# Sending token rows to experts: one-hot products on chip in place of a scatter to HBM and a load for each expert

## The chip, the cores and the metric

The kernel runs on one core of one Trainium2 chip. The metric is device time in microseconds (us). TensorE (PE) multiplies, VectorE (DVE) and ScalarE (ACT) work elementwise, GpSimd (POOL) does small things and indirect DMAs, SyncE (SP) issues DMAs. All weights lie in HBM, in float32.

## The reference, cut to what matters

Two layers, each a mixer (a gated delta rule in layer 0, latent attention in layer 1), then a mixture of experts, then a gated embedding. 512 tokens of 1024 numbers, 64 experts, each token goes to two of them, with width 256 inside an expert:

```
h = rms_norm(x, norm_ffn_g[i])
x = x + hierarchical_moe(h, moe_router_group[i], moe_router_expert[i],
                         moe_w_gate_up[i], moe_w_down[i])
...
gu = xb @ w_gate_up[e]
return (jax.nn.silu(gu[:, :MOE_FF]) * gu[:, MOE_FF:]) @ w_down[e]
```

One expert's weights are 2 MB (gate and up, 1024 by 512) and 1 MB (down, 256 by 1024), so a layer reads 192 MB of them whatever the tokens choose. The gain of the norm, `norm_ffn_g`, is applied where the rows have been transposed, with D on the partitions.

## The kernel before

The program is a row of stages, each a block in which every engine has its own list; at a block's end all engines meet. For each layer: mixer, `stage_norm`, `stage_route`, `stage_experts`, `stage_overflow`, `stage_combine`, `stage_norm`, `stage_ple`. There is no scheduler: the order on each engine is the order written, and semaphores count.

`stage_norm` scales the 512 rows of `g.x` by 1/rms into `g.xn` (four tiles of 128 rows; DVE does tiles 0 and 2, ACT tiles 1 and 3, lines L193 and L182), and PE transposes each tile in 8 pieces (L207), every piece the columns k, k+8, k+16, ... of the tile. It runs six times in the program.

`stage_route` makes the logits and, on DVE, a slot number for each token and choice: expert e owns slots 32e to 32e+31, and what does not fit goes to overflow blocks behind them. POOL then scatters the unscaled rows of `g.xn` with 8 indirect DMAs into `rows_in` (HBM), at these slots, and waits until they have landed. Slots that no token has must hold zeros: `zero_rows` writes them once, from the gated delta stage, 8 times 1.5 MB for `rows_in` and 8 times 0.5 MB for the overflow part of `rows_out`.

`stage_experts` goes over 64 experts in 16 passes of four. SP keeps a ring of four weight buffers (`w_ring`), plus a fifth buffer for the last expert alone. It issues on one queue, for expert b+4: gate/up weights when gate/up of expert b has been multiplied, down weights when down of expert b has, and then the 32 rows of expert b+4 (`big<-rows_in`, 128 KB, 32 partitions). On PE the order for expert b is: `rows` (8 transposes of 32 rows, L464 and L466), `down` of expert b-1 (a small product L491 that turns the hidden rows, then L498), `gate_up` of expert b (L480; four column groups of 32 work side by side). DVE applies the gain to the transposed rows (`xT`, L523), and makes silu(gate)*up with ACT (`sg` L554 on ACT; `um` L527 and `h` L532 on DVE); DVE copies the turned hidden rows (`hTe`, L537). ACT takes the result out (`y`, L558) and issues four stores of 32 KB to `rows_out`.

`stage_overflow` does the same for the blocks of 32 slots that overflow; there are none in layer 0 and one in layer 1. `stage_combine` gathers each token's two rows from `rows_out`.

Of the kernel before, what the change touches and what calls it, by code (L numbers as in the profile page):

```python
# [49 lines left out]
def make_shared(nc, ctx):  # L50
# [20 lines left out]
    g.iota_b = sb("iota_b", [P, OVER])  # L71
    g.gains = sb("gains", [P, 6, KD])
# [7 lines left out]
ZERO_ROWS = ROWS // 8  # L80
# [21 lines left out]
def stage_setup(nc, g, m, gd, a):  # L102

    step, small, xin = g.sem("setup_step"), g.sem("small_loaded"), g.sem("x_loaded")
    with nc.Block() as block:
# [12 lines left out]
        def _(pool):  # L118
# [25 lines left out]
            for q in range(2):  # L144
# [5 lines left out]
                           allow_small_or_imprecise_dtypes=True))  # L150
            done(pool.iota(g.iota_b[:, :], pattern=[[1, OVER]], base=0, channel_multiplier=0,
# [3 lines left out]
def square_sums(act, g, t, scratch, signal):  # L155

    act.activation(scratch[:, t * D:(t + 1) * D], g.x[:, t, :], ACT.Square, accum_out=g.ss[:, t:t + 1]).then_inc(signal, 1)


def stage_norm(nc, g, tag, gain, sync_work=None, summed=True):  # L160
# [6 lines left out]
    with nc.Block() as block:  # L167
# [4 lines left out]
        def _(act):  # L172
# [39 lines left out]
def moe_memory(nc, ctx, g):  # L212
# [19 lines left out]
    m.destf = sb("destf", [P, 2, T])  # L232
    m.dest = [sb(f"dest{k}_{t}", [P, 1], U32) for k in range(2) for t in range(T)]
# [3 lines left out]
    m.xT = [sb(f"xT{i}", [P, KD, SLOTS]) for i in range(2)]  # L237
# [5 lines left out]
    m.xs = [g.big[0:SLOTS, 4096 + D * i:4096 + D * (i + 1)] for i in range(NBUF)]  # L243
# [6 lines left out]
    m.xd = nc.dram_tensor("rows_in", [ROWS, D], F32, kind="Internal").ap()  # L250
# [5 lines left out]
    m.over_w, m.over_rows = ([g.sem(f"over{l}_{n}_loaded") for l in range(2)] for n in ("w", "rows"))  # L256
# [18 lines left out]
def stage_route(nc, g, m, a, layer):  # L275
# [5 lines left out]
    both, counted, rows = g.sem(tag + "_onehots"), g.sem(tag + "_counted"), g.sem(tag + "_dest")  # L281
    sent = g.sem(tag + "_rows_sent")
    with nc.Block() as block:
# [34 lines left out]
        def _(dve):  # L318
# [87 lines left out]
        @block.gpsimd  # L406
        def _(pool):
            for i in range(2 * T):
                pool.wait_ge(rows, i + 1)
                pool.indirect_dma_start(m.xd, bass.IndirectOffsetOnAxis(ap=m.dest[i][:, 0:1], axis=0),  # L410
                                        g.xn[:, i % T, :], None).then_inc(sent, 16)
            pool.wait_ge(sent, 16 * 2 * T)


def stage_experts(nc, g, m, a, layer):
# [4 lines left out]
    xs_in = [g.sem(f"{tag}_rows_in{i}") for i in range(NBUF)]  # L420
    names = "xt xT gu sg um h2 ht hT dn y".split()
    S = {n: g.sem(f"{tag}_{n}") for n in names}
    y_out = [g.sem(f"{tag}_y_out{i}") for i in range(2)]
    gcol = g.gains[:, 2 + layer, :].unsqueeze(2).to_broadcast([P, KD, SLOTS])
    PASSES = EXPERTS // NBUF

    with nc.Block() as block:
        @block.sync
        def _(sp):
            for i in range(NBUF):  # L430
                sp.dma_start(m.xs[i], m.xd[SLOTS * i:SLOTS * (i + 1), :]).then_inc(xs_in[i], 16)

            def load_turn(it, weights=NBUF):
                for i in range(NBUF):
                    last = NBUF * (it - 1) + i + 1
                    if i < weights:
                        sp.wait_ge(S["gu"], last)
                        load_expert(sp, m, a, layer, i, NBUF * it + i, loaded[i], (S["dn"], last))
                    else:
                        sp.wait_ge(S["dn"], last)  # L440
                    sp.dma_start(m.xs[i], m.xd[bass.ds(SLOTS * (NBUF * it + i), SLOTS), :]).then_inc(xs_in[i], 16)
# [11 lines left out]
        def _(pe):  # L453
            def buffer(it, i):

                return NBUF if i == NBUF - 1 and isinstance(it, int) and it == PASSES - 1 else i

            def rows(it, i):
                j = i % 2
                pe.wait_ge(xs_in[i], 16 * (it + 1))  # L460
                if not (isinstance(it, int) and it == 0 and i < 2):
                    pe.wait_ge(S["xT"], NBUF * it + i - 1)

                pe.matmul(g.bank[j][:, 0:SLOTS], m.xs[i][:, 0::KD], g.ident[0:SLOTS, 0:SLOTS], start=True, stop=True)  # L464
# [1673 lines left out]
```

## Time and profile before

| | us |
|---|---|
| median of 3 runs | 2622.18 |
| lowest and highest run | 2597.74, 2625.62 |
| profiled execution, its own time | 2628.38 |
| span from its first to its last instruction | 2626.7 |
| busy PE, DVE, ACT, POOL in it | 2123.4, 722.0, 503.3, 147.9 |

The mean granted TensorE clock of the profiled execution is 0.831 of full speed; a granted clock of 0.50 is the lower level, 1.2 GHz, and 1.00 the upper one, 2.4 GHz. A row of the timeline gives the start, the time from the first to the last of the merged instructions, the engine, line and operation, tiles and shapes, the count, and in square brackets the idle time before it with what ended it. A float32 matmul stands in the trace as two records, so a count of 64 is 32 matmuls in the code.

### The profile page before, as it was taken

What the parts mean: (1) busy time and instruction counts of PE and PEld (TensorE: products, weight loads), DVE (VectorE), ACT (ScalarE), POOL (GpSimd) and SP (SyncE); (2) the same over time, 40 slices, a digit from 0 to 9 for tenths busy, and PEclk for the clock granted to TensorE, in tenths of its full rate; (3) what the DMA queues carried; (4) which work ended last, traced back from release to release, by engine and by line L of the source; (5) the groups of instructions that cost most, each with busy time, mean ns of one, the idle gap of its engine ahead of it and who ended that gap; (6) DMA issues with size and microseconds to landing.
All of it is one profiled execution on the core that took longest, in us unless ns stands there. A gap on an engine that the chain in (4) does not pass through costs nothing. (4 is left out here: it accounts for less than half of the span.)

```text
span 2626.7 us, 43611 instructions
## 1 busy us (share of the span) xinstructions
PE 2123.4 (81%) x16471; PEld 1406.4 (54%) x16471; DVE 722.0 (27%) x1857; ACT 503.3 (19%) x1115; POOL 147.9 (6%) x174
## 2 busy tenths in 40 slices
PE   5999999995984777777777889999757777777767
PEld 4466666665434555555554455544445555555543
DVE  1555555553013111111112235540221111111122
ACT  3233333331111000000003323330200000000031
POOL 1111111111001000000001000000010000000010
PEclk8999999995997767777677999999966677677779
DMA  3733323322506999999984111113369999999831
GB/s 84 103 72 88 85 87 93 94 46 70 197 23 248 385 384 379 378 388 390 388 325 159 49 43 30 30 57 154 129 251 374 380 383 385 384 379 377 319 136 40
DMA packets 213675, 549.17 MB, mean 209 GB/s; under 512 B 69968, under 2 KB 149712, under 8 KB 196848
## 3 DMA queue, kind: packets, MB, share of 16 engines
q1 hardware_dynamic: 184240, 514.64, 55.5%
q10 hardware_dynamic: 24768, 16.94, 2.1%
q0 software_dynamic: 4608, 16.78, 1.7%
q8 instruction: 39, 0.64, 0.1%
q14 instruction: 20, 0.16, 0.0%
HBM read 502.51 MB, written 45.78 MB: 209 GB/s over the span
## 5 line engine op out<-in xcount | busy, mean ns | idle before, releaser
L480 PEld LDWEIGHTS bank<-w_ring,xT 128*32 128x32 f32 x8064 | 355.1, 159 | 72.9 <-issue 53.4
L480 PE MATMUL bank<-w_ring,xT 128*32 128x128 f32 x8064 | 387.3, 372 | 1.2 <-DVE xT L523 1.2
L1632 PE MATMUL bank<-hT,w_ring 128*128 128x512 f32 x768 | 343.6, 598 | 0.0
L464 PE MATMUL bank<-ident,big 32*128 32x32 f32 x256 | 85.1, 415 | 283.2 <-DMA big<-rows_in 283.2
L498 PE MATMUL bank<-w_ring,hTe 128*32 128x256 f32 x2016 | 230.4, 603 | 39.9 <-DVE hTe L537 39.9
L464 PEld LDWEIGHTS bank<-ident,big 32*128 32x128 f32 x256 | 70.0, 320 | 321.2 <-DMA big<-rows_in 257.2
L1286 PE MATMUL bank<-w_ring,big 128*128 128x512 f32 x512 | 224.1, 601 | 6.9 <-PEq L1555 5.9
L1632 PEld LDWEIGHTS bank<-hT,w_ring 128*128 128x128 f32 x768 | 142.9, 192 | 160.6 <-issue 159.9
L527 DVE TENSOR_TENSOR um<-bank,half 128x128 f32<-128x128 f32 x128 | 37.3, 291 | 614.9 <-ACT sg L554 614.9
L558 ACT ACTIVATE y<-bank 128x256 f32<-128x256 f32 x128 | 49.1, 383 | 712.4 <-PE bank L498 705.2
L1286 PEld LDWEIGHTS bank<-w_ring,big 128*128 128x128 f32 x512 | 98.5, 193 | 132.5 <-issue 132.5
L466 PEld LDWEIGHTS bank<-ident,big 32*128 32x128 f32 x896 | 132.8, 226 | 0.0
L498 PEld LDWEIGHTS bank<-w_ring,hTe 128*32 128x32 f32 x2016 | 71.8, 150 | 112.4 <-DVE hTe L537 61.2
L537 DVE COPY hTe<-bank 128x64 f32<-128x64 f32 x128 | 28.7, 224 | 337.5 <-PE bank L491 337.5
L466 PE MATMUL bank<-ident,big 32*128 32x32 f32 x896 | 118.4, 277 | 0.0
L762 PE MATMUL bank<-w_ring,hT 128*128 128x512 f32 x256 | 110.3, 593 | 3.0 <-PEq L167 3.0
L554 ACT ACTIVATE sg<-bank 128x64 f32<-128x64 f32 x128 | 28.6, 223 | 337.6 <-PE bank L480 325.5
L207 PE MATMUL bank<-ident,big 128*128 128x128 f32 x192 | 37.4, 384 | 59.4 <-DVE big L193 59.4
L696 POOL DMA_INDIRECT big<-rows_out,dest x16 | 18.9, 1183 | 1170.4 <-POOLq L591 1166.1
L762 PEld LDWEIGHTS bank<-w_ring,hT 128*128 128x128 f32 x256 | 48.5, 190 | 63.6 <-issue 63.6
L491 PE MATMUL bank<-sel,h 128*128 128x64 f32 x256 | 75.3, 389 | 5.9 <-DVE h L532 5.9
L1774 DVE SCALAR_TENSOR_TENSOR w_ring<-bank,gdn_conv_w_now,w_ring 128x511 f32<-128x511 f32 (+2 forms) x96 | 71.0, 746 | 25.4 <-ACT w_ring L1929 23.1
(303 smaller groups left out, 2423.3 us busy)
## 6 DMA issues: line engine op xcount, KB each, us to landing
w_ring<-in_moe_w_gate_up SPq DMA_DIRECT2D x127, 2048.0 KB, 20.0
w_ring<-in_moe_w_down SPq DMA_DIRECT2D x127, 1024.0 KB, 22.1
big<-rows_in SPq DMA_DIRECT2D x129, 128.0 KB, 22.1
rows_out<-y ACTq DMA_DIRECT2D x516, 32.0 KB, 6.6
w_ring<-in_gdn_w_in SPq DMA_DIRECT2D x16, 1024.0 KB, 6.7
rows_in<-rank SPq DMA_DIRECT2D x8, 1536.0 KB, 10.0
w_ring<-in_gdn_w_in SPq DMA_DIRECT2D x16, 512.0 KB, 4.8
w_ring<-in_ple_w_gate SPq DMA_DIRECT2D x2, 4096.0 KB, 12.9
```

The source lines that it names most:

```text
L207: last = pe.transpose(halves[t][h][:, k * P:(k + 1) * P], g.xn[:, t, KD // 2 * h + k::KD], g.ident[:, :])
L464: pe.matmul(g.bank[j][:, 0:SLOTS], m.xs[i][:, 0::KD], g.ident[0:SLOTS, 0:SLOTS], start=True, stop=True)
L466: last = pe.transpose(g.bank[j][:, SLOTS * k:SLOTS * (k + 1)], m.xs[i][:, k::KD], g.ident[0:SLOTS, 0:SLOTS])
L480: last = pe.matmul(g.bank[2 + j][32 * q:32 * q + 32, 0:P].rearrange("p (h c) -> p h c", h=2), m.xT[j][:, k, :], w[:, q], start=k == 0, sto ...
L491: pe.matmul(g.bank[4 + r][:, 0:2 * SLOTS], m.h2[r][:, :, :].rearrange("p h c -> p (h c)"), g.sel[:, :, :].rearrange("p i s -> p (i s)"), s ...
L498: last = pe.matmul(g.bank[6 + r][32 * q:32 * q + 32, 0:256], m.hTe[r][:, n, :], m.dn[j][:, n, 256 * q:256 * (q + 1)], start=n == 0, stop=n ...
L527: dve.tensor_tensor(m.um[j][:, :, :], g.bank[2 + j][:, 64:128].unsqueeze(1).to_broadcast([P, 2, 64]), g.half[:, :].unsqueeze(2).to_broadca ...
L558: act.activation(m.y[j][:, :], g.bank[6 + j][:, 0:256], ACT.Copy).then_inc(S["y"], 1)
L762: last = pe.matmul(g.bank[n % 3][:, :], g.hT[:, k, t * P:(t + 1) * P], s.wg[:, k, 512 * h:512 * (h + 1)], start=k == 0, stop=k == KD - 1)
L1286: last = pe.matmul(g.bank[2 * t + n][:, :], oT[:, k, t * P:(t + 1) * P], w[:, 512 * n:512 * (n + 1)], start=k == 0, stop=k == HEADS - 1)
L1632: last = pe.matmul(g.bank[PROJ[tile]][:, :], weights(tile)[:, k, :], g.hT[:, k, :], start=k == 0, stop=k == KD - 1)
L1774: dve.scalar_tensor_tensor(out=c[:, lag:], in0=src[:, 0:SEQ - lag], scalar=cw[:, CONV - 1 - lag:CONV - lag], in1=c[:, lag:], op0=ALU.mult, ...
```

## The change

Rows are no longer sent through HBM. `stage_norm` writes `g.xn` dealt: column q*8+k of x goes to place k*128+q, so that the eight pieces which PE transposes are each 128 numbers in a row; the read of x is now strided. `stage_route` copies the slot numbers once more (`destq`, DVE) and its scatter on POOL is gone. `zero_rows` fills only `rows_out`.

For each pass of four experts DVE makes a 0/1 matrix `sel` of 512 tokens by 128 slots (`select`: two compares, a sum, and the slot numbers lowered by 128 for the next pass). PE multiplies it with the normed rows: for each of 8 pieces k, 4 matmuls over the four token tiles with the piece as 128x128 weights and `sel` as the 128 moving columns, which gives the transposed rows of four experts at once, in two banks. DVE applies the gain in two instructions of 128x512 (`turned`). `xT`, `sel` and `sel1` lie where the loaded rows lay. The order on PE for an expert is now gate/up, a part of the next pass's dispatch (3, 2, 2 or 1 of the 8 pieces), down of the same expert. The first pass's dispatch stands whole ahead of the first expert. SP loads only weights in this stage. The overflow block is dispatched in the same way, with 32 slots. The loop now holds two passes.

```diff
@@ stage_norm @@
-                act.activation(g.xn[:, t, :], g.x[:, t, :], ACT.Copy, scale=g.rstd[:, t:t + 1]).then_inc(xn[t], 1)
+                act.activation(dealt(g.xn[:, t, :]), by_place(g.x[:, t, :]), ACT.Copy, scale=g.rstd[:, t:t + 1]).then_inc(xn[t], 1)
...
-                dve.tensor_scalar(g.xn[:, t, :], g.x[:, t, :], g.rstd[:, t:t + 1], None, ALU.mult).then_inc(xn[t], 1)
+                dve.tensor_scalar(dealt(g.xn[:, t, :]), by_place(g.x[:, t, :]), g.rstd[:, t:t + 1], None, ALU.mult).then_inc(xn[t], 1)
@@ zero_rows @@
-    rows = m.xd[bass.ds(ZERO_ROWS * n, ZERO_ROWS), :]
-    sp.dma_start(rows.rearrange("(p r) (a c) -> p (r a) c", p=P, a=4),
-                 m.zeros.unsqueeze(1).to_broadcast([P, 4 * ZERO_ROWS // P, 256])).then_inc(m.rows_zeroed, 16)
@@ stage_route @@
+            done(dve.tensor_copy(m.destq[:, :, :], m.destf[:, :, :]))
...
-        @block.gpsimd
-        def _(pool):
-            for i in range(2 * T):
-                pool.wait_ge(rows, i + 1)
-                pool.indirect_dma_start(m.xd, bass.IndirectOffsetOnAxis(ap=m.dest[i][:, 0:1], axis=0),
-                                        g.xn[:, i % T, :], None).then_inc(sent, 16)
-            pool.wait_ge(sent, 16 * 2 * T)
+def select(dve, m, slots, step, count, free=None):
+    iota = m.iota_s[:, 0:slots].unsqueeze(1).to_broadcast([P, T, slots])
+    def of(k):
+        return m.destq[:, k, :].unsqueeze(2).to_broadcast([P, T, slots])
+    if free:
+        dve.wait_ge(*free)
+    dve.tensor_tensor(m.sel[:, :, 0:slots], iota, of(0), ALU.is_equal).then_inc(step, 1)
+    dve.tensor_tensor(m.sel1[:, :, 0:slots], iota, of(1), ALU.is_equal).then_inc(step, 1)
+    dve.wait_ge(step, count + 2)
+    dve.tensor_tensor(m.sel[:, :, 0:slots], m.sel[:, :, 0:slots], m.sel1[:, :, 0:slots], ALU.add).then_inc(step, 1)
+    dve.tensor_scalar(m.destq[:, :, :], m.destq[:, :, :], -float(slots), None, ALU.add).then_inc(step, 1)
+    dve.wait_ge(step, count + 4)
@@ stage_experts, PE @@
-            def rows(it, i):
-                j = i % 2
-                pe.wait_ge(xs_in[i], 16 * (it + 1))
...
+            def dispatch(it, ks):
+                if 0 in ks:
+                    pe.wait_ge(S["sel"], 4 * it + 4)
+                for k in ks:
+                    if k % 4 == 0 and not is_int(it, 0):
+                        pe.wait_ge(S["xT"], 2 * (it - 1) + k // 4 + 1)
+                    for t in range(T):
+                        last = pe.matmul(g.bank[k // 4][:, P * (k % 4):P * (k % 4 + 1)], dealt(g.xn[:, t, :])[:, k, :], m.sel[:, t, :],
+                                         start=t == 0, stop=t == T - 1)
...
-            def turn(it):
+            def turn(it, side):
                 for i in range(NBUF):
-                    rows(it, i)
-                    if not (isinstance(it, int) and it == 0 and i == 0):
-                        down(it, i)
-                    gate_up(it, i)
+                    gate_up(it, side, i)
+                    if not is_int(it, PASSES - 1):
+                        dispatch(it + 1, ((0, 1, 2), (3, 4), (5, 6), (7,))[i])
+                    down(it, i)
@@ stage_experts, DVE @@
+                if i in (1, 3) and not is_int(it, PASSES - 1):
+                    turned(it + 1, 1 - side, i // 2)
...
+                if i == 3 and not is_int(it, PASSES - 1) and not is_int(it, PASSES - 2):
+                    select(dve, m, P, S["sel"], 4 * (it + 2), (S["xt"], 2 * it + 4))
```

On PE, in the loop over the passes, one expert stood thus before (L464 and L466 the 8 transposes, L491 and L498 down of the expert before, L480 gate/up):

```order
L464 MATMUL bank<-ident,big 128x32
L466 MATMUL bank<-ident,big 128x32 x7
L491 MATMUL bank<-sel,h_0 128x64
L498 MATMUL bank<-w_ring,hTe 32x256 x8
L473 REGISTER_ALU
L480 MATMUL bank<-w_ring,xT 32x128 x32
```

Now the first expert of a pass and the start of the second stand thus (L499 gate/up, L483 the dispatch of the next pass, L509 and L516 down of the same expert):

```order
L499 MATMUL bank<-w_ring,big 32x128 x32
...
L483 MATMUL bank<-big 128x128 x12
L506 REGISTER_ALU
L509 MATMUL bank<-sel,h_0 128x64
L516 MATMUL bank<-w_ring,hTe 32x256 x8
L499 MATMUL bank<-w_ring,big 32x128 x32
L483 MATMUL bank<-big 128x128 x8
```

What moved: 8 small transposes ahead of each expert's down have become 12, 8, 8 and 4 full matmuls behind each expert's gate/up, and an expert's down now follows its own gate/up.

On SP, one expert of the loop before, and the same place now:

```order
L269 DMA w_ring<-in_moe_w_gate_up 128x4096
L272 ISA [waits gd_diag_in]
L272 DMA w_ring<-in_moe_w_down 128x2x1024
L441 ISA
L441 DMA big<-rows_in 32x1024
```

```order
L279 DMA w_ring<-in_moe_w_gate_up 128x4096
L282 ISA [waits gd_k_beta]
L282 DMA w_ring<-in_moe_w_down 128x2x1024
L456 REGISTER_ALU
```

The names of the semaphores in these rows are those of the first owner of the semaphore. The row load is gone; nothing else on the queue changes.

On DVE, the last part of a pass in the loop now (L542 the gain on four pieces, L567 `hTe`, then `select`); before, a pass had four of `xT<-bank,gains 128x256` and nothing like `select`:

```order
L542 TENSOR_TENSOR big<-bank,gains 128x512
L567 COPY hTe<-bank 128x64
L427 ISA
L428 TENSOR_TENSOR big<-iota_s,dest_now 128x512
L429 TENSOR_TENSOR big<-iota_s,dest_now 128x512
L430 ISA
L431 TENSOR_TENSOR big<-big 128x512
L432 TENSOR_SCALAR dest_now<-dest_now 128x8
```

The compares for the pass after next stand behind the last copy of a pass and ahead of the next pass's first `um`.

## Rows read from the trace of the kernel before

**Rows 1.** Windows: stretch, its length, busy time of each engine, granted clock, DMA share, GB/s.

```profile
856.00:1366.00 510.00, 384.14 (x5267) 296.12 (x5262) 67.92 (x229) 34.96 (x115) 0.00 (x0) 0.71 1.02 384
1370.00:1374.00 4.00, 3.69 (x43) 2.44 (x46) 0.59 (x2) 0.38 (x1) 0.00 (x0) 0.50 0.19 75
...
1962.00:2472.00 510.00, 378.08 (x5098) 290.54 (x5096) 66.53 (x224) 33.97 (x112) 0.00 (x0) 0.70 1.01 378
...
789.00:799.00 10.00, 8.36 (x66) 8.20 (x64) 2.08 (x3) 4.29 (x16) 0.00 (x0) 0.88 1.00 418
```

**Rows 2.** DMA issues: count, KB each, median us to landing.

```profile
big<-rows_in SPq DMA_DIRECT2D x129, 128.0 KB, 22.1
rows_in<-rank SPq DMA_DIRECT2D x8, 1536.0 KB, 10.0
```

**Rows 3.** Timeline of PE, layer 0, the experts near the end.

```profile
1368.65 0.68 PE L464 MATMUL bank<-ident,big 32*128 32x32 f32 x2 [2.82 <-DMA big<-rows_in]
...
1370.01 0.69 PE L491 MATMUL bank<-sel,h 128*128 128x64 f32 x2
...
1371.02 1.93 PE L498 MATMUL bank<-w_ring,hTe 128*32 128x256 f32 x16 [0.32 <-DVE hTe L537]
...
1372.73 3.03 PE L480 MATMUL bank<-w_ring,xT 128*32 128x128 f32 x64
...
1377.32 0.66 PE L464 MATMUL bank<-ident,big 32*128 32x32 f32 x2 [1.57 <-DMA big<-rows_in]
...
1381.39 3.64 PE L480 MATMUL bank<-w_ring,xT 128*32 128x128 f32 x64
```

**Rows 4.** Timeline of PE, layer 0, the second expert, while its weights were there.

```profile
844.39 0.43 PE L491 MATMUL bank<-sel,h 128*128 128x64 f32 x2
...
845.14 1.07 PE L498 MATMUL bank<-w_ring,hTe 128*32 128x256 f32 x16 [0.32 <-DVE hTe L537]
...
846.03 1.93 PE L480 MATMUL bank<-w_ring,xT 128*32 128x128 f32 x64
...
847.89 0.66 PE L464 MATMUL bank<-ident,big 32*128 32x32 f32 x2
```

**Rows 5.** Timeline, layer 0, from the routing's end to the first expert.

```profile
824.94 0.14 DVE L404 TENSOR_SCALAR tbl<-cs 1x1 int32<-1x1 f32 x1
...
839.95 3.18 PE L480 MATMUL bank<-w_ring,xT 128*32 128x128 f32 x64 [0.61 <-DVE xT L523]
...
843.33 0.37 SPq L269 DMA_DIRECT2D w_ring<-in_moe_w_gate_up  x1
```

**Rows 6.** Timeline, layer 1: its first weight load, and its last wait for rows.

```profile
1939.61 0.36 SPq L269 DMA_DIRECT2D w_ring<-in_moe_w_gate_up  x1
...
2484.57 0.68 PE L464 MATMUL bank<-ident,big 32*128 32x32 f32 x2 [3.20 <-DMA big<-rows_in]
```

**Rows 7.** Timeline of PE, layer 0, the last expert.

```profile
1387.94 1.93 PE L480 MATMUL bank<-hT,xT 128*32 128x128 f32 x64
...
1392.49 1.94 PE L498 MATMUL bank<-last_down,hTe 128*32 128x256 f32 x16 [0.32 <-DVE hTe L537]
```

**Rows 8.** Timeline of PE: dense 128x128x128 matmuls of the mixer, transposes of the norm.

```profile
150.28 1.95 PE L1642 MATMUL bank<-w_ring 128*128 128x128 f32 x16
...
786.83 5.88 PE L207 MATMUL bank<-ident,big 128*128 128x128 f32 x32 [7.11 <-DVE big L193]
```

**Rows 9.** Timeline of PE, layer 1, rows of the overflow block.

```profile
2506.76 4.00 PE L605 MATMUL bank<-ident,big 32*128 32x32 f32 x16 [5.13 <-issue]
```

**Rows 10.** DVE groups: busy time, mean ns; then one row of the timeline.

```profile
L785 DVE TENSOR_TENSOR big<-w_ring,big 128x512 f32<-128x512 f32 x16 | 11.1, 693 | 94.2 <-ACT big L772 94.2
...
L193 DVE TENSOR_SCALAR big<-x_res,rstd 128x1024 f32<-128x1024 f32 x12 | 8.5, 750 | 52.0 <-ACT rstd L179 52.0
...
L1801 DVE COPY gdn_diag_turned<-gdn_diag 64x256 f32<-64x256 f32 x8 | 3.0, 370 | 0.3
...
803.89 0.61 DVE L350 TENSOR_REDUCE r_ing<-rank_tmp 128x32 f32<-128x256 f32 x1
```

More of the change, by code:

```diff
@@ L150, in _ @@
                            allow_small_or_imprecise_dtypes=True))
+            done(pool.iota(g.iota_s[:, :], pattern=[[1, P]], base=0, channel_multiplier=0,
+                           allow_small_or_imprecise_dtypes=True))
             done(pool.iota(g.iota_b[:, :], pattern=[[1, OVER]], base=0, channel_multiplier=0,
@@ L236, in moe_memory @@
     m.tbl = sb("tbl", [1, OVER + 1], I32)
-    m.xT = [sb(f"xT{i}", [P, KD, SLOTS]) for i in range(2)]
+    free = g.big[:, 4096:8192]
+    m.xT = [free[:, 1024 * i:1024 * (i + 1)].rearrange("p (k s) -> p k s", k=KD) for i in range(2)]
+    m.sel = free[:, 2048:2560].rearrange("p (t s) -> p t s", t=T)
+    m.sel1 = free[:, 2560:3072].rearrange("p (t s) -> p t s", t=T)
+    m.destq = sb("dest_now", [P, 2, T])
     m.sg = [sb(f"sg{i}", [P, 64]) for i in range(2)]
@@ L255, in moe_memory @@
     m.ple_in = [g.sem(f"ple{l}_p_loaded") for l in range(2)]
-    m.over_w, m.over_rows = ([g.sem(f"over{l}_{n}_loaded") for l in range(2)] for n in ("w", "rows"))
+    m.over_w = [g.sem(f"over{l}_w_loaded") for l in range(2)]
     return m
@@ L280, in stage_route @@
     vs, ex_in, ex = g.sem(tag + "_step"), g.sem(tag + "_exp_in"), g.sem(tag + "_exp")
-    both, counted, rows = g.sem(tag + "_onehots"), g.sem(tag + "_counted"), g.sem(tag + "_dest")
-    sent = g.sem(tag + "_rows_sent")
+    both, counted = g.sem(tag + "_onehots"), g.sem(tag + "_counted")
     with nc.Block() as block:
@@ L419, in stage_experts, with is_int @@
     loaded = m.loaded[layer]
-    xs_in = [g.sem(f"{tag}_rows_in{i}") for i in range(NBUF)]
-    names = "xt xT gu sg um h2 ht hT dn y".split()
+    names = "sel xt xT gu sg um h2 ht hT dn y".split()
     S = {n: g.sem(f"{tag}_{n}") for n in names}
     y_out = [g.sem(f"{tag}_y_out{i}") for i in range(2)]
-    gcol = g.gains[:, 2 + layer, :].unsqueeze(2).to_broadcast([P, KD, SLOTS])
+    gcol = g.gains[:, 2 + layer, :]
     PASSES = EXPERTS // NBUF
+    def is_int(v, n):
+        return isinstance(v, int) and v == n
     with nc.Block() as block:
@@ L429, in _ @@
         def _(sp):
-            for i in range(NBUF):
-                sp.dma_start(m.xs[i], m.xd[SLOTS * i:SLOTS * (i + 1), :]).then_inc(xs_in[i], 16)
             def load_turn(it, weights=NBUF):
-                for i in range(NBUF):
+                for i in range(weights):
                     last = NBUF * (it - 1) + i + 1
[L436 to L441, printed above, removed]
+                    sp.wait_ge(S["gu"], last)
+                    load_expert(sp, m, a, layer, i, NBUF * it + i, loaded[i], (S["dn"], last))
             with sp.Fori(1, PASSES - 1) as it:
@@ L602, in _ @@
             with pe.If(n > 0), pe.Fori(0, n) as it:
-                pe.wait_ge(m.over_rows[layer], 16 * (it + 1))
+                pe.wait_ge(S["sel"], 4 * it + 4)
                 for k in range(KD):
-                    last = pe.matmul(g.bank[0][:, SLOTS * k:SLOTS * (k + 1)], m.xs[0][:, k::KD],
-                                     g.ident[0:SLOTS, 0:SLOTS], start=True, stop=True)
+                    for t in range(T):
+                        last = pe.matmul(g.bank[0][:, SLOTS * k:SLOTS * (k + 1)], dealt(g.xn[:, t, :])[:, k, :], m.sel[:, t, 0:SLOTS],
+                                         start=t == 0, stop=t == T - 1)
                 last.then_inc(S["xt"], 1)
```

92 lines of the change are left out of this document (52 added, 40 removed).

## Prediction

> **What bounds the kernel now.** I read the windows first, since shares of the whole span mix stages. In both expert stages the DMA engines are full: share 1.02 and 1.01 over 510 us each, at 384 and 378 GB/s, with PE busy 75% at a granted clock of 0.71 and 0.70 [rows 1]. The timeline then says who waits: PE idles 2.82 and 1.57 us ahead of its transposes until rows land, which queue behind the weights (22.1 us from issue to landing) [rows 2, 3]. So the stage is set by DMA, and the reader should ask of this change what it does to the bytes on the queue, and only then what it does to PE. Two edges are not DMA's: the lead-in, from the routing's last DVE step at 825.1 to the first weight load of the stage at 843.33 [rows 5], and the tail, from the last wait for rows at 1377.32 [rows 3] to the end of the last down at 1394.43 [rows 7].
>
> The DMA-bound part runs in layer 0 from 843.33 to 1377.32, 534.0 us, and in layer 1 from 1939.61 to 2484.57, 545.0 us [rows 3, 5, 6]. It holds 59 experts' loads, 9.05 and 9.24 us each. The mean engine is done earlier (share 0.19 in 1370 to 1374 [rows 1], while PE still waits for rows), so the slowest DMA engines end the stage, and I take the whole stretch as theirs.
>
> **Bytes off the queue.** An expert moves 3072 KB of weights, 128 KB of rows in and 128 KB out. Rows in are 128 of 3328, 3.85%. Of 534.0 and 545.0 us that is 20.5 and 21.0: **-41.5 us**. No row shows this queue without rows. Bounds: nothing at all, if the slowest engine is slow for another reason; and the other way, the pure weight loads of the norm and router ran at 418 GB/s against 384 [rows 1]: 3200 KB (3.28 MB) at 418 is 7.84 us against 8.87 for the present 3.41 MB at 384, 1.03 us times 118, -121 us. I take the share by bytes, since the mean rate in rows 1 already has all three kinds in it.
>
> The Trainium skill (SBUF — State Buffer, "Door 1: The DMA port swizzle") says that a transfer which touches partitions 0 to 31 reaches 8 of 16 ports and has half the asymptotic rate; by it the rows, which land on 32 partitions, cost about twice their bytes, and their removal would give -83 instead of -41.5. The second rival below is this mechanism, priced from rows.
>
> **PE work in the loop.** Off: 8 small transposes per expert. On: 16 records of 128x128x128 per expert on average (24, 16, 16, 8). Dense ones at full clock stand at (1.95 - 0.27)/15 = 0.11 us each [rows 8], so 1.8 us; at the lower clock I scale by gate/up's 3.64 to 1.93 [rows 3, 4], 0.21, so 3.4 us. The period without any DMA wait is then, at full clock, 1.86 (gate/up, start to start) + 1.8 + 0.75 (L491 to L498) + 0.89 (L498 to L480) = **5.3 us** [rows 4]; at the lower clock 3.64 + 3.4 + 1.01 + 1.71 = **9.8 us** [rows 3]. DMA will need 9.05 - 0.35 = 8.7. PE is covered if its mean granted clock is above about 0.58 (85% of the time at 9.8 pace and 15% at 5.3 give one expert in 8.7 us). It is 0.70 now with 25% idle, and more work should not lower it. So this costs 0. The wait of down for `h` lies beside the dispatch part, 0.9 us or more: in rows 7 it is what is left of the 4.55 us between the two starts after 1.93 and 0.75, 1.9 us, where ACT comes late from its stores; 1.1 is my estimate where it doesn't.
>
> DVE gets `select` (three of 128x512 at 0.69 [rows 10] and a small one, about 2.4 us per pass) and two gains of 0.69 in place of four smaller ones: it is busy 68 of 510 us [rows 1], and `select` stands where the next `um` is at least a down and a gate/up away (2.8 us). Cost 0; without that cover, each us that it is late would be a us per four experts on PE, which still has slack.
>
> **Lead-in.** The scatter, its landing, the first row load and 8 transposes go. In their place, after 825.1: 0.5 for the added copy and the change of block (an estimate with no row of its own; within 1 us it moves nothing), `select` 2.4, so PE starts at 828.0. The first dispatch is 64 records after an idle: the norm's 32 transposes, also after an idle, took 5.88 us, and 32 more at 0.11 are 3.5 [rows 8], so 9.4, to 837.4; gain 0.85; gate/up starts at 838.3 (before 839.95) and, since the clock has risen by then, takes 1.93 instead of 3.18; the first load goes out at 840.5 instead of 843.33 [rows 4, 5]: -2.8 us, in both layers **-5.6**. Bounds: all at full clock -5.1, all at the lower clock +2.8, per layer.
>
> **Tail.** Before, after the last landing: 17.1 us. Now the last pass has no dispatch, and down 61 is done while the weights of 62 land: gate/up of 62 to its down 5.9 (3.64 at the lower clock, plus `h`'s wait of 1.1 and 1.01, a bit more where ACT is late), 1.71, then 4.55 and 1.94 as in rows 7: 14.1. That is -3.0 per layer, **-6.0**. Bounds -4 and 0 per layer.
>
> **Overflow block in layer 1.** 16 records of 4.00 us [rows 9] become a small `select` (1.1) and 64 records, 9.4 as above; gate/up behind it is then at full clock, -1.7: **+4.8** (+3 to +11).
>
> **Norms.** DVE reads x with a stride of 8 numbers. It takes 750 ns for 128x1024, fast for its size; a copy that reads with a stride of 16 numbers took 370 ns for 256 [rows 10], which scales to about 1.0 us; the reduction with a stride of 8 took 0.61 for 256, which scales to 2.0. PE waits for tile 0 alone (tiles 1 to 3 have 1.5 us or more of transposes ahead of them), so +0.25 to +1.3 per norm; I take +0.5, nearer the copy, which is of the same kind: **+3.0** for six (1.5 to 7.8). ACT's tiles have the cover of tile 0. The same section's page of the Trainium skill (SBUF — State Buffer, "Door 1: The DMA port swizzle", its note on cachelines) speaks against this edit: fp32 may be strided for free up to 4 numbers, and each access to a new 16-byte line pays. That would be the upper end, +7.8 and not +3.0.
>
> **Zero fill.** 8 issues of 1.5 MB leave SP's queue in the delta stage [rows 2]. They stand last in an iteration, behind weights wanted two iterations on, and no engine waits for them: 0. POOL's wait for the scatter held nothing else. One more iota in the setup lies under SP's first issues: 0.
>
> **Sum.** -5.6 - 41.5 - 6.0 + 4.8 + 3.0 = -45.3. On the profiled execution's own 2628.4: 2583.1. The median of the runs is 0.24% lower, so **2577 us**, 1.7% faster. About 1% is what a measurement of this kernel can tell from no change.
>
> **Rivals.**
> 1. PE becomes the bound (slower). Place: the loop over passes. If the clock stays at its lower level under the new pattern, an expert takes 9.8 us against 9.05 and 9.24: +44 and +33 us on 59 experts each. With lead-in, tail, overflow and norms (-3.8) that is +73, about 2695. It decides when the mean granted clock falls below 0.58. For it: down's first rows run at the lower clock after every wait, and waits of 1 us for `h` now stand in the middle of an expert's work. Against it: gate/up of 3.03 us in rows 3 shows the clock rising within an expert's work, and with no wait for DMA it stays up (rows 4).
> 2. Rows on 32 partitions cost DMA more than their bytes: at twice, -83 in place of -41.5, 2536. For it: 418 GB/s of pure weights against 384. Against: 128 KB out per expert stays, in 1 KB pieces, and may be what lowers the rate.
> 3. The rows were hidden anyway: the slowest DMA engine is held by something else, or the queue's rate falls with the bytes. Only the edges are left: -3.8, 2618, no measurable change. That the change doesn't do what it says is excluded, as the row load is off SP's list.
>
> **How the numbers follow.** Forecast 0.60 (own range 2550 to 2603: bounds of norms, lead-in, overflow and clock), rival 1 0.12, rival 2 0.15, rival 3 0.13. The range leaves out rival 1 beyond its start and the far end of rival 2: 2525 to 2628. Faster by over 1% (below 2596): most of the forecast and rival 2, 0.69; within 1%: rival 3 and the rest of the forecast, 0.20; slower: 0.11.
>
> **What would show it.** In the windows of the expert stages: the DMA share stays at 1.0, GB/s near 384, and the distance from the first weight load to the last expert's wait shrinks from 534 to about 513 us. PE's wait in the loop is then for weights, ahead of gate/up, 0.5 to 3 us each. If PE waits for nothing and DMA's share is below 0.95, rival 1 holds; if GB/s rises above 400, rival 2; if the distance stays, rival 3. The first gate/up should start 13 us after the routing ends, the norm's DVE rows should be near 1.0 us. The prediction is wrong above all if the granted clock in the loop is not what it is now.

## The result, and the profile after

The changed kernel takes 2474.7 us (median of 4 executions, 2472.6 to 2481.9) against 2613.3 us for the kernel before on the same chip: ratio 0.946, 95% interval 0.942 to 0.950. That is 5.4% faster. Another series of runs of the same kernel gave 0.950 (0.947 to 0.953). The forecast was 2577 us, with a range down to 2525: right in sign, with far too small a gain. The profiled executions are 2626.7 us (span before) and 2470.8 us (after), 155.9 us apart. The kernel below with the norm in x's order was profiled in an execution of 2536 us, over 1.5% above its fastest, so its time is that of the other three, and its profile is read for single instructions and waits.

The windows of the two expert stages come first. The columns are those of [rows 1].

```profile
856.00:1290.00 434.00, 327.00 (x5532) 267.79 (x5522) 88.15 (x251) 34.57 (x114) 0.00 (x0) 0.91 1.02 423
1876.00:2290.00 414.00, 313.39 (x5292) 258.17 (x5284) 85.71 (x243) 32.97 (x109) 0.00 (x0) 0.90 1.02 422
```

The DMA engines are as full as before (1.02), but they move 423 and 422 GB/s where they moved 384 and 378 [rows 1]. A queue that is as full at a higher rate has cheaper bytes, not only fewer of them. PE's granted clock is 0.91 and 0.90 where it was 0.71 and 0.70. The waits of PE, in total, times and longest:

```profile
PE bank L499 <- DMA w_ring<-in_moe_w_down: 159.2, 88, 3.8
```

PE still waits for DMA, now for weights and ahead of gate/up. So the stage is DMA's, before and after. Its edges, in layer 0 from the routing's end on (timeline, several engines), answer to [rows 4, 5]:

```profile
819.31 0.14 DVE L416 TENSOR_SCALAR tbl<-cs 1x1 int32<-1x1 f32 x1
...
820.00 0.69 DVE L428 TENSOR_TENSOR big<-iota_s,dest_now 128x512 f32<-128x512 f32 x1 [0.55 <-PEq L292]
...
822.16 9.47 PE L483 MATMUL bank<-big 128*128 128x128 f32 x64 [15.86 <-DVE dest_now L432]
832.50 1.96 PE L499 MATMUL bank<-w_ring,big 128*32 128x128 f32 x64 [0.88 <-DVE big L542]
...
834.67 0.36 SPq L279 DMA_DIRECT2D w_ring<-in_moe_w_gate_up  x1
...
838.74 1.93 PE L499 MATMUL bank<-w_ring,big 128*32 128x128 f32 x64
840.60 2.05 PE L483 MATMUL bank<-big 128*128 128x128 f32 x16
842.49 0.33 PE L509 MATMUL bank<-sel,h 128*128 128x64 f32 x2
843.14 1.07 PE L516 MATMUL bank<-w_ring,hTe 128*32 128x256 f32 x16 [0.32 <-DVE hTe L567]
844.03 1.93 PE L499 MATMUL bank<-w_ring,big 128*32 128x128 f32 x64
```

From 838.74 to 844.03 one expert takes 5.3 us with its share of the dispatch. The last wait for weights and the last expert of layer 0, and the first load and last wait of layer 1, answer to [rows 3, 6, 7]:

```profile
1298.17 3.29 PE L499 MATMUL bank<-w_ring,big 128*32 128x128 f32 x64 [1.05 <-DMA w_ring<-in_moe_w_down]
...
1308.72 1.07 PE L516 MATMUL bank<-last_down,hTe 128*32 128x256 f32 x16 [0.32 <-DVE hTe L567]
...
1855.68 0.35 SPq L279 DMA_DIRECT2D w_ring<-in_moe_w_gate_up  x1
...
2321.33 3.49 PE L499 MATMUL bank<-w_ring,big 128*32 128x128 f32 x64 [2.25 <-DMA w_ring<-in_moe_w_down]
```

From the first load to the last wait it is 463.5 us in layer 0 (before 534.0) and 465.7 in layer 1 (before 545.0 [rows 6]): 149.8 us of the 155.9 went here, 7.86 and 7.89 us per expert instead of 9.05 and 9.24.

The overflow block (PE, layer 1) answers to [rows 9], and the norms' groups (DVE, then ACT) to [rows 10]:

```profile
2341.16 13.86 PE L641 MATMUL bank<-big 128*128 128x32 f32 x64 [5.87 <-DVE dest_now L432]
2355.63 3.62 PE L649 MATMUL bank<-w_ring,big 128*32 128x128 f32 x64 [0.61 <-DVE big L669]
```

```profile
L200 DVE TENSOR_SCALAR big<-x_res,rstd 128x1024 f32<-128x1024 f32 x12 | 13.4, 1157 | 53.4 <-ACT rstd L186 53.4
...
L189 ACT ACTIVATE big<-x_res,rstd 128x1024 f32<-128x1024 f32 x12 | 25.5, 2175 | 0.2
```

### The profile page after: what moved, and what is told of

Same layout as the page of the kernel before. It is cut to its first block and busy times, and to the rows that moved or that the text cites. A ratio compares the mean times of both kernels' runs of the same rounds, so it can differ in the third digit from the quotient of the medians.

```text
span 2470.8 us, 45054 instructions
## 1 busy us (share of the span) xinstructions
PE 2028.3 (82%) x17415; PEld 1369.8 (55%) x17415; DVE 781.0 (32%) x1927; ACT 513.8 (21%) x1115; POOL 130.1 (5%) x159
## 5 line engine op out<-in xcount | busy, mean ns | idle before, releaser
L499 PE MATMUL bank<-w_ring,big 128*32 128x128 f32 x8064 | 300.0, 311 | 171.7 <-DMA w_ring<-in_moe_w_down 159.2
L499 PEld LDWEIGHTS bank<-w_ring,big 128*32 128x32 f32 x8064 | 262.2, 125 | 224.7 <-DMA w_ring<-in_moe_w_down 144.8
L483 PE MATMUL bank<-big 128*128 128x128 f32 x2048 | 283.0, 296 | 31.7 <-DVE dest_now L432 31.7
L483 PEld LDWEIGHTS bank<-big 128*128 128x128 f32 x2048 | 259.7, 206 | 61.0 <-DVE dest_now L432 32.5
L516 PE MATMUL bank<-w_ring,hTe 128*32 128x256 f32 x2016 | 136.6, 389 | 46.4 <-DVE hTe L567 46.4
L516 PEld LDWEIGHTS bank<-w_ring,hTe 128*32 128x32 f32 x2016 | 53.0, 110 | 86.0 <-DVE hTe L567 63.8
L1335 DVE TENSOR_TENSOR x_res<-bank,x_res 128x512 f32<-128x512 f32 x16 | 11.1, 691 | 222.1 <-PE bank L1323 222.1
L214 PEld LDWEIGHTS bank<-ident,big 128*128 128x128 f32 x192 | 34.8, 204 | 65.0 <-DVE big L200 65.0
L1740 PE MATMUL bank<-w_ring 128*128 128x64 f32 x384 | 51.6, 285 | 22.7 <-DVE w_ring L1590 22.7
L1740 PEld LDWEIGHTS bank<-w_ring 128*128 128x128 f32 x384 | 50.6, 206 | 26.9 <-DVE w_ring L1590 23.4
```

The costliest lines, as they stand in the source:

```text
L214: last = pe.transpose(halves[t][h][:, k * P:(k + 1) * P], dealt(g.xn[:, t, :])[:, KD // 2 * h + k, :], g.ident[:, :])
L483: last = pe.matmul(g.bank[k // 4][:, P * (k % 4):P * (k % 4 + 1)], dealt(g.xn[:, t, :])[:, k, :], m.sel[:, t, :], start=t == 0, stop=t == ...
L499: last = pe.matmul(g.bank[2 + j][32 * q:32 * q + 32, 0:P].rearrange("p (h c) -> p h c", h=2), m.xT[side][:, k, SLOTS * i:SLOTS * (i + 1)], ...
L516: last = pe.matmul(g.bank[6 + r][32 * q:32 * q + 32, 0:256], m.hTe[r][:, n, :], m.dn[j][:, n, 256 * q:256 * (q + 1)], start=n == 0, stop=n ...
L1740: last = pe.matmul(g.bank[2 + i][:, 64 * t:64 * (t + 1)].rearrange("p (n c) -> p n c", c=1 << lv), s.A[i][:, t, :], odd(s.TT[i], lv, t), s ...
```

## Experiments

Where a run is said to add a load, it is built from the changed kernel. "Per expert" is the stretch from a stage's first weight load to the start of PE's gate/up for the last expert loaded in the stage (in the kernel before, to its rows; in most runs this is PE's last wait for DMA), divided by 59; GB/s is that of a window of 400 to 460 us inside the stage of layer 0 (kernel before: 510 us). Code is cut at the lines with three dots.

| kernel | median us | ratio to before, 95% | per expert, layer 0 | GB/s |
|---|---|---|---|---|
| before | 2612 to 2619 | 1 | 9.05 | 384 |
| changed | 2474.7 | 0.946 (0.942 to 0.950) | 7.86 | 423 |
| changed, second series | 2482.4 | 0.950 (0.947 to 0.953) | 7.89 | 422 |
| + 32 x 4 KB, partitions 0 to 31 | 2630.1 | 1.004 (1.002 to 1.006) | 9.16 | 381 |
| + 64 x 2 KB, partitions 0 to 63 | 2628.4 | 1.003 (1.001 to 1.006) | 9.25 | 375 |
| + 64 x 2 KB, partitions 32 to 95 | 2518.1 | 0.962 (0.956 to 0.967) | 8.24 | 421 |
| + 32 x 4 KB, every fourth partition | 2520.6 | 0.961 (0.958 to 0.964) | 8.21 | 422 |
| + 128 x 1 KB, all partitions | 2524.9 | 0.964 (0.961 to 0.967) | 8.25 | 420 |
| + 16 x 4 KB, partitions 0 to 15 | 2548.6 | 0.974 (0.969 to 0.980) | 8.45 | 405 |
| rows through DRAM, loaded by pass | 2505.9 | 0.957 (0.952 to 0.962) | 8.14 | 423 |
| norm in x's order | 2500.3 | 0.956 (0.951 to 0.961) | 8.18 | 409 |
| overflow dispatched early | 2472.2 | 0.947 (0.944 to 0.950) | 7.86 | 423 |
| one store per expert | 2470.8 | 0.946 (0.943 to 0.949) | 7.87 | 423 |

### Give the row load back, to 32 partitions

The theory after the result: what cost so much was not the rows' bytes but where they landed. The load goes where the old one stood on SP's list, and nothing reads it.

```diff
+            def extra(it, i):
+                if not is_int(it, 0):
+                    sp.wait_ge(ex_in[i], 16 * it)
+                sp.dma_start(m.ex[i][0:SLOTS, :], a["x"][0][bass.ds(SLOTS * it, SLOTS), :]).then_inc(ex_in[i], 16)
...
             def load_turn(it, weights=NBUF):
-                for i in range(weights):
+                for i in range(NBUF):
...
+                    extra(it, i)
```

> The changed kernel, with 128 KB of extra rows loaded per expert behind its down weights, where the kernel before loaded its rows: 32 pieces of 4 KB to partitions 0 to 31, taken from the input x, never read. It computes what the changed kernel does. Theory A (the landing on 32 partitions slows the whole queue): nearly all of the surprise comes back, 1.0 to 1.15 us per expert times 118, +118 to +136 on 2475, so 2593 to 2611, with 384 to 390 GB/s in the expert stages. Theory B (only bytes count in this queue, and the old rate came from something else): 131072 bytes at 423 GB/s are 0.31 us, times 118 +37, 2512, at 423 GB/s. Theory C (it was the source, an internal tensor in DRAM): as B, since this source is an input.

Measured: 2630.1 us, 155 more than the changed kernel, so theory A has the direction and falls short in size (118 to 136), and the run is even 0.4% over the kernel before. Windows of its stages:

```profile
900.00:1360.00 460.00, 311.65 (x4950) 254.60 (x4938) 80.45 (x227) 30.54 (x101) 0.00 (x0) 0.84 1.02 381
...
1980.00:2460.00 480.00, 333.89 (x5186) 273.89 (x5186) 84.88 (x238) 31.75 (x105) 0.00 (x0) 0.84 1.02 380
```

The rate is back at 381 with the DMA share unchanged. The source here is an input and not an internal tensor, so theory C falls; theory B falls with it. This one load, 4% more bytes, takes back the whole of the change's gain.

### The same bytes elsewhere in SBUF

Two runs, each beside the one before:

```diff
-                sp.dma_start(m.ex[i][0:SLOTS, :], a["x"][0][bass.ds(SLOTS * it, SLOTS), :]).then_inc(ex_in[i], 16)
+                sp.dma_start(m.ex[i][0:P:4, :], a["x"][0][bass.ds(SLOTS * it, SLOTS), :]).then_inc(ex_in[i], 16)
...
-                sp.dma_start(m.ex[i][0:SLOTS, :], a["x"][0][bass.ds(SLOTS * it, SLOTS), :]).then_inc(ex_in[i], 16)
+                sp.dma_start(m.ex[i][:, 0:256], a["x"][0][bass.ds(SLOTS * it, SLOTS), :].rearrange("r (b c) -> (r b) c", b=4)).then_inc(ex_in[i], 16)
```

> As e1, the same 32 pieces of 4 KB, but landing on partitions 0, 4, 8 and so on up to 124. Theory A (which partitions a load lands on): +37, 2512, at 423 GB/s, since all of SBUF's ports take part. Theory D (any small load among the large ones disturbs the queue, by its number or by its pieces): as e1, +118 to +136.

> As e1, the same 128 KB per expert, as 128 pieces of 1 KB on all 128 partitions. Theory A: +37, 2512. Theory D: as e1, or more, as there are four times the pieces.

Measured: 2520.6 and 2524.9 us. Window of the spread rows, layer 0:

```profile
856.00:1310.00 454.00, 333.61 (x5602) 273.17 (x5606) 90.50 (x256) 35.06 (x115) 0.00 (x0) 0.90 1.02 422
```

422 GB/s: the load now costs its bytes, 8.21 - 7.86 = 0.35 us per expert (128 of 3200 KB are 4%, 0.31 us). With the same 32 pieces on partitions 0 to 31 it costs 9.16 - 7.86 = 1.30. Nothing differs but the partitions, so theory D (small loads as such) falls. Pieces of 1 KB cost no more than pieces of 4 KB within what these intervals tell.

### Number of partitions, or which

```diff
+                sp.dma_start(m.ex[i][0:64, 0:512], a["x"][0][bass.ds(SLOTS * it, SLOTS), :].rearrange("r (b c) -> (r b) c", b=2)).then_inc(ex_in[i], 16)
...
+                sp.dma_start(m.ex[i][32:96, 0:512], a["x"][0][bass.ds(SLOTS * it, SLOTS), :].rearrange("r (b c) -> (r b) c", b=2)).then_inc(ex_in[i], 16)
```

> As the run that added 32 pieces of 4 KB to partitions 0 to 31 (2630), the same 128 KB per expert, as 64 pieces of 2 KB to partitions 0 to 63. Theory P (ports of SBUF: partitions 32 to 63 share the ports of 0 to 31, as the Trainium skill's page SBUF - State Buffer, Door 1: The DMA port swizzle, has it): as that run, 2615 to 2635. Theory N (what counts is the number of partitions or of pieces): between, 2560 to 2575 if the cost goes with the inverse of the number of partitions, from 2630 at 32 and 2525 at 128.

> The same 64 pieces of 2 KB, to partitions 32 to 95. Theory P: 32 to 63 and 64 to 95 have different ports, 16 in all, so as the spread rows, 2515 to 2530. Theory N: as partitions 0 to 63, 2560 to 2575.

Two runs with one shape, 64 pieces of 2 KB, that differ by a shift of 32 partitions. Windows of each, the first to 0 to 63, the second to 32 to 95:

```profile
900.00:1300.00 400.00, 272.89 (x4246) 223.57 (x4244) 70.63 (x198) 26.25 (x87) 0.00 (x0) 0.83 1.02 375
```

```profile
900.00:1300.00 400.00, 288.67 (x4802) 236.57 (x4802) 77.56 (x219) 29.72 (x98) 0.00 (x0) 0.89 1.02 421
```

2628.4 against 2518.1 us. Twice the partitions help nothing as long as they are 0 to 63, and a shift by 32 takes the whole excess away. The number of partitions is not what counts. The Trainium skill (SBUF — State Buffer, "Door 1: The DMA port swizzle") gives a map of SBUF's partitions onto 16 ports: partitions 0 to 63 reach no more than the 8 ports of 0 to 31, and 64 to 127 the other 8; so 32 to 95, or every fourth of 128, reach all 16. The traces agree in these five placements: 381 and 375 GB/s for the two with 8 ports by the map, 420 to 422 for the three with 16. The ports themselves are not seen in a trace.

The trace also holds the time of every packet, and it tells who pays. Means from 900 to 1290 us, in ns; the 2 KB packets are the added rows, the others are gate/up weights, down weights and stores, which are the same in both runs:

| run | gate/up, 16 KB | down, 4 KB | store, 1 KB | added rows, 2 KB |
|---|---|---|---|---|
| rows on 0 to 63 | 702 | 175 | 48 | 97 |
| rows on 32 to 95 | 614 | 160 | 46 | 84 |

With 128, 256, 128 and 64 such packets per expert over 16 DMA engines, the differences make 0.70 + 0.24 + 0.02 + 0.05 = 1.01 us per expert, and 9.25 - 8.24 = 1.01 was measured. So only a twentieth of this difference lies in the rows' own packets; the rest is that the weights' packets in the same queue take longer. The same 16 KB packets took 675 ns in the kernel before, 612 in the changed one, 688 with rows on 0 to 31 and 613 with spread rows.

### Half the bytes, on half the partitions

```diff
+                sp.dma_start(m.ex[i][0:16, :], a["x"][0][bass.ds(16 * it, 16), :]).then_inc(ex_in[i], 16)
```

> As the run with 32 pieces of 4 KB on partitions 0 to 31, but 16 pieces of 4 KB on partitions 0 to 15: half the bytes, the same bytes for each port that is touched. If the fullest port sets the price: as with 32 rows, +155, 2630. If each byte that lands badly has the same price: half of it, +78, 2552. By bytes alone: +20, 2495.

Measured 2548.6 us, +74:

```profile
900.00:1300.00 400.00, 284.49 (x4704) 232.49 (x4704) 76.80 (x216) 29.20 (x96) 0.00 (x0) 0.89 1.02 405
```

About half of the price (+155) for half of the bytes: as far as these two points tell, each byte that lands badly has its price. The theory of the fullest port, which would give 2630, falls.

### Before's way through DRAM, with another landing

The converse: scatter, zero fill and norm of the kernel before, but one row load per pass of four experts, to 128 partitions. The diff is against the kernel before; the order on PE is the changed kernel's.

```diff
-    m.xs = [g.big[0:SLOTS, 4096 + D * i:4096 + D * (i + 1)] for i in range(NBUF)]
+    m.xs = [free[:, 2048 + D * i:2048 + D * (i + 1)] for i in range(2)]
...
-                    sp.dma_start(m.xs[i], m.xd[bass.ds(SLOTS * (NBUF * it + i), SLOTS), :]).then_inc(xs_in[i], 16)
+                sp.dma_start(m.xs[side], m.xd[bass.ds(P * it, P), :]).then_inc(xs_in[side], 16)
...
-                    last = pe.transpose(g.bank[j][:, SLOTS * k:SLOTS * (k + 1)], m.xs[i][:, k::KD],
-                                        g.ident[0:SLOTS, 0:SLOTS])
+                    last = pe.transpose(g.bank[k // 4][:, P * (k % 4):P * (k % 4 + 1)], m.xs[side][:, k::KD], g.ident[:, :])
```

> The rows go through DRAM as in the kernel before (norm in the order of x, scatter, zero fill), but the load is one of 512 KB per pass of four experts, onto all 128 partitions, and TensorE turns it with 8 transposes of 128 by 128 per pass; the rest is the changed kernel's. The bytes per expert are those of the kernel before. Theory A (the landing on 32 partitions was the cost): the stage runs at 420 GB/s, +46 on the changed kernel for the bytes as in the spread run, lead-in +6, overflow block -11, norms -2: 2505 to 2525, ratio to the kernel before about 0.96. Theory D (rows through DRAM or small loads as such): near the kernel before, 2600.

Measured 2505.9 us, ratio 0.957, just as theory A has it. Window, layer 0:

```profile
856.00:1310.00 454.00, 301.72 (x4821) 212.24 (x4819) 62.62 (x203) 35.28 (x116) 0.00 (x0) 0.76 1.02 423
```

423 GB/s with all of the old bytes in the queue, and 8.14 us per expert, 0.28 over the changed kernel for the bytes. The granted clock is 0.76 here, and it was 0.84 in the run with rows on 0 to 31 at 381 GB/s. So some four fifths of the change's gain (4.3 of 5.0 to 5.4%) are to be had without any dispatch on TensorE, and a higher clock of PE is not what made the queue faster.

### The norm in x's order

The norm stores its rows in the order of x (ACT's tiles likewise), and PE reads them with the stride, in the norm's transposes too.

```diff
-                dve.tensor_scalar(dealt(g.xn[:, t, :]), by_place(g.x[:, t, :]), g.rstd[:, t:t + 1], None, ALU.mult).then_inc(xn[t], 1)
+                dve.tensor_scalar(g.xn[:, t, :], g.x[:, t, :], g.rstd[:, t:t + 1], None, ALU.mult).then_inc(xn[t], 1)
...
-                        last = pe.matmul(g.bank[k // 4][:, P * (k % 4):P * (k % 4 + 1)], dealt(g.xn[:, t, :])[:, k, :], m.sel[:, t, :],
+                        last = pe.matmul(g.bank[k // 4][:, P * (k % 4):P * (k % 4 + 1)], g.xn[:, t, k::KD], m.sel[:, t, :],
```

> The changed kernel with the norm's rows stored in the order of x again, and TensorE reading them with a stride of 8 numbers in the transposes and in the dispatch products. Theory: the norms' DVE rows fall from 1.1 to 0.75 us and ACT's from 2.1 to 1.14, each norm is 0.4 to 1 us shorter, -3 to -6 in all, about 2470, and the dispatch products cost what they did, since they lie under DMA. Rival: TensorE's strided read makes the first dispatch of each layer and the overflow block longer by more than the norms give, 2476 to 2480.

Measured 2500 us (2495, 2500 and 2519): 18 to 26 slower than the two series of the changed kernel, where I expected 4 faster. The interval of its ratio, 0.951 to 0.961, lies above that of the first series and touches that of the second (0.947 to 0.953). Its timeline of PE, layer 0, in the loop, then its window:

```profile
962.74 1.93 PE L499 MATMUL bank<-w_ring,big 128*32 128x128 f32 x64
...
968.57 1.94 PE L499 MATMUL bank<-w_ring,big 128*32 128x128 f32 x64
970.44 5.97 PE L483 MATMUL bank<-big 128*128 128x128 f32 x24
976.25 0.33 PE L509 MATMUL bank<-sel,h 128*128 128x64 f32 x2
976.90 1.07 PE L516 MATMUL bank<-w_ring,hTe 128*32 128x256 f32 x16 [0.32 <-DVE hTe L567]
977.79 1.93 PE L499 MATMUL bank<-w_ring,big 128*32 128x128 f32 x64
979.65 4.08 PE L483 MATMUL bank<-big 128*128 128x128 f32 x16
```

```profile
856.00:1310.00 454.00, 409.22 (x5628) 367.11 (x5631) 92.43 (x257) 34.83 (x115) 0.00 (x0) 0.97 1.00 409
```

16 records of the dispatch (8 products) take 4.08 us where they took 2.05: here the norm's rows are the stationary operand, and a stationary operand read with a stride of 8 numbers loads slower. The groups of the weight load say by how much, with the stride and then without:

```profile
L483 PEld LDWEIGHTS bank<-big 128*128 128x128 f32 x919 | 223.2, 334 | 11.7 <-issue 11.7
```

```profile
L483 PEld LDWEIGHTS bank<-big 128*128 128x128 f32 x896 | 111.8, 203 | 13.7 <-issue 13.7
```

From gate/up to gate/up it is 5.8 us with 8 records, 9.2 with 24 and 7.3 with 16, so four experts take 5.8 + 9.2 + 7.3 + 7.3 = 29.6 us of PE, 7.4 each even at a clock of 0.97, against DMA's 7.9. What gate/up waited for from 856 to 1310 us is this, in total, times and longest:

```profile
PE bank L499 <- issue: 20.9, 4, 7.1
```

Not one wait for weights: in this execution PE sets the pace of the stage. The two pairs of waits stand in the middle of a gate/up, the profile names nothing that ended them, and each pair puts PE back by 13 us (1022.07 to 1050.28 us holds what takes 15.0 elsewhere). At 7.4 against 7.9 PE gains some 0.4 us on DMA with each expert, and four experts' weights lie ready at the start, so after 13 us lost it does not come up to DMA again within the stage; this is worked out and was not tried. The changed kernel has one pair in its two stages, in layer 1 (10.7 us), and three in its second profile, and its stretches are longer by some 2 us for each: with 5.3 us of work in 7.9, PE makes up for them. What these waits are stays open, and so does how many of them the three faster executions had. Plain to see are the first dispatches of the two layers, 15.55 and 15.54 us instead of 9.47 and 9.10, 12.5 us in all; how the rest divides stays open. The dealt storage, which I had costed as a loss of 3 us, is worth some 20.

### A second profile, the overflow block, the stores

> The changed kernel itself, for a second profile beside the others of this call. 2475 within 0.3%. If the 6.5 us by which its stages ahead of the first FFN norm were shorter than before belong to the change, the profile shows the norm's weight loads at 776 again; if they are a thing of one run, at 776 to 784, as in the other kernels.

Measured 2482.4 us. The weight load of the first FFN norm, in the first profile of the changed kernel and in this one (before: 782.86):

```profile
776.40 0.33 SPq L279 DMA_DIRECT2D w_ring<-in_moe_w_gate_up  x1
```

```profile
782.44 0.33 SPq L279 DMA_DIRECT2D w_ring<-in_moe_w_gate_up  x1
```

The 6.5 us ahead of it are not the change's; the zero fill cost nothing that shows. Between its two series the changed kernel differs by 0.3%.

> The changed kernel, with the rows of the first overflow blocks dispatched in the last pass, where TensorE waits for weights 2 to 3 us per expert, so that the overflow stage begins with its gate and up products. In layer 1, of the 30.8 us from the end of the last down to the combine's first product, 5.87 (wait for the one-hots) + 13.86 + 0.61 go and some 5 us of the change of stage stay: -15; in layer 0, without an overflow block, 0 to +1. 2460 beside the changed kernel's 2475, by 0.6%. Rival: the 32 products in the last pass lie on the path of the tail, and half of the gain is lost, 2467.

```diff
-                    if not is_int(it, PASSES - 1):
+                    if is_int(it, PASSES - 1):
+                        dispatch(it + 1, ((0, 1, 2), (3, 4, 5), (6, 7), ())[i])
+                    else:
                         dispatch(it + 1, ((0, 1, 2), (3, 4), (5, 6), (7,))[i])
```

Measured 2472.2 us beside 2482.4 in the same series: 10 faster, where 15 was forecast, but the two intervals (0.944 to 0.950, 0.947 to 0.953) meet, so as a time it is likely and not shown. The DVE part moves with it. The mechanism is seen in the timeline of PE, layer 1:

```profile
2344.68 1.91 PE L516 MATMUL bank<-last_down,hTe 128*32 128x256 f32 x16 [0.32 <-DVE hTe L570]
2351.47 3.64 PE L656 MATMUL bank<-w_ring,big 128*32 128x128 f32 x64 [4.88 <-PEq L450]
...
2362.68 1.94 PE L770 MATMUL bank<-ident,w_ring 128*128 128x128 f32 x8 [4.69 <-PEq L630]
```

From the end of the last down to the combine 16.1 us, where the changed kernel has 30.8: the 14.7 expected. Part of it is given back: in layer 0, without a block, the same stretch to the combine's first large product is 12.0 us instead of 10.5.

```diff
-                for q in range(4):
-                    act.dma_start(m.yd[bass.ds(SLOTS * b, SLOTS), 256 * q:256 * (q + 1)],
-                                  m.y[j][32 * q:32 * q + 32, :]).then_inc(y_out[j], 16)
+                act.dma_start(m.yd[bass.ds(SLOTS * b, SLOTS), :].rearrange("s (q c) -> (s q) c", q=4),
+                              m.y[j][:, :]).then_inc(y_out[j], 16)
```

> The changed kernel, with each expert's 128 KB of output rows stored in one transfer from all 128 partitions, to one contiguous stretch of DRAM, in place of four transfers from 32 partitions each (quarters of rows then stand at other places in DRAM, so the output differs). Theory S (a store that reads 32 partitions slows the queue as a load to 32 partitions does): the rate in the expert stages rises above 423 GB/s, and 20 to 110 us go. Theory A as found so far (the four stores together touch all of SBUF's ports equally, and the rate is already the highest seen): within 5 us of the changed kernel.

This kernel leaves out the order of the output rows: quarters of them stand at other places. Measured 2470.8 us: no more than 0.5% from the changed kernel, at the same 423 GB/s. The stores, four from 32 partitions each that together cover all 128, take nothing from the rate. Theory S falls.

## Why the prediction was wrong

**What bounds the kernel** held: DMA is full in both stages before and after, PE waits for it, and the edges are where they were put.

**Bytes off the queue** is the step that failed. It priced the rows at their share of the bytes, 41.5 us, "since the mean rate in rows 1 already has all three kinds in it". The stretches shrank by 70.5 and 79.3, 149.8 us. A mean rate over three kinds says nothing of what each kind costs, and the mix was the point. The spread run puts the bytes at 0.35 us per expert, 41 us in 118: so the bytes themselves were priced rightly. The rest, some 110 us, is the landing on partitions 0 to 31, 1.30 - 0.35 = 0.95 us per expert.

**Rival 2** named this mechanism with 0.15 and priced it at twice the bytes, -83. The runs have it at 1.30 / 0.35, nearly four times. Doubled time for the rows alone was the thought behind that price. The packets show otherwise: with rows on 0 to 63 the rows' own took 97 ns instead of 84, and the weights' 16 KB packets 702 instead of 614, and there are many more of them. Why a weight packet takes longer beside such rows no trace shows. The argument against it, that the stores in 1 KB pieces may be what lowers the rate, is refuted by the changed kernel itself, which keeps them at 423 GB/s, and by the run with one store. The far bound of -121 was too near by its own working: its price after, 7.84 us per expert at 418 GB/s, is what was measured (7.86 and 7.89), but it was set against 8.87 from the window's rate and not against the stretches' 9.05 and 9.24, which would have given -154. The 418 GB/s of weights alone was thus the row to go by, and the range ended at 2525, short of even the -121.

**PE work in the loop** cost 0, and 5.3 us per expert at full clock was measured as forecast. What I did not see is how much hung on the dealt storage: with strided rows the same products take PE to 7.4 us per expert, next to DMA's 7.9, and with its interruptions PE, not DMA, bounds the profiled execution: the place that rival 1 named, reached by another road than the clock. The deciding clock of 0.58 was worked out for a need of 8.7 us; against 7.9 the margin was narrower than the text had it, and the clock rose to 0.91, which the text did not count on.

**Lead-in**: `select` ran 820.00 to 822.1 and the first dispatch took 9.47 us, forecast 9.4. From the FFN norm's first weight load to the loop's first it is 58.3 us where it was 60.5 (with 0.4 more for the norm in it), and in layer 1, from the load of the last expert's weights, 38.7 where it was 42.1; -2.8 each was the forecast. **Tail**: 11.6 and 14.0 us after the last wait in place of 17.1 and 17.1, so -8.6 for -6.0; in layer 0 gate/up of the last expert ran at full clock right behind. **Overflow block**: 30.8 us from the last down to the combine against 20.3, +10.6 for +4.8. The 64 records took 13.86 us and not 9.4: after an idle of 5.87 us they ran at the lower clock (granted 0.50), and so did gate/up behind them, 3.62 us for the 1.9 that was forecast, to the upper end of the bounds. **Norms**: DVE's rows take 1157 ns, close to the 1.0 us taken, and PE's wait ahead of the transposes grew from 5.89 to 6.28 us (the norms behind the combine), 0.4 for each where 0.5 was forecast. The note on cachelines in the Trainium skill (SBUF — State Buffer, "Door 1: The DMA port swizzle"), by which the prediction gave +7.8, has the direction right: a stride of 8 numbers costs DVE 1.5 times and ACT 1.9 times (1142 to 2175 ns). **Zero fill**: 0, as forecast.

Of 155.9 us between the profiles, 149.8 are the stretches, 8.6 the tails, 5.6 the lead-ins, 6.5 a difference of the executions ahead of the stage; 10.6 and some 4 for norms and the rest went the other way. What stays open is why the run with the rows on 32 partitions is 0.4% slower than the kernel before. Its profile is 3.9 us longer, and 3.5 of that lies in the two stretches (540.5 and 542.0 against 534.0 and 545.0). Its stages have eight waits inside gate/up that the profile puts down to nothing, 47 us in all, and the kernel before has none; that they are the reason is not shown.

## What to carry to other kernels

In a full queue, ask of each transfer which partitions it touches before asking how many bytes it has: 4% of the bytes, landing on 0 to 31, brought the whole queue from 422 to 381 GB/s, while 4 KB rows on every fourth partition, or one load of 128 rows for four experts, cost about their bytes alone. The price is not seen in the badly placed transfer but in its neighbours. A mean rate over several kinds of transfer prices none of them; find a stretch, or make a run, that lacks the one you mean to remove. And where a matmul's stationary operand would be read with a stride, let the engine that writes it, with time to spare, store it dealt.

## What the runs showed of the hardware

Placement alone moved a queue at DMA share 1.02 between 375 and 422 GB/s, and the share did not tell: look at GB/s beside it. 128 KB per expert to partitions 0 to 31 or 0 to 63 cost 1.3 to 1.4 us, to 32 to 95, to every fourth or to all 128 it cost 0.35 to 0.39. Rows on 0 to 63 lengthened the weights' 16 KB packets from 614 to 702 ns, and their own 2 KB packets from 84 to 97. A 128x128 weight load took 334 ns on average with a stride of 8 numbers (clock 0.97) and 203 without (clock 0.91).
